# Context squares summed by a tree of GpSimd adds, and six row buffers for the first frames' residual

## The chip, the cores and the metric

The kernel runs on the 8 cores of one Trainium2 chip. Each core works alone on its share; nothing is exchanged. The metric is the device time of the slowest core in microseconds (us), median of several executions.

## What is computed

One layer of a streaming encoder: a pre-RMSNorm and one input projection whose columns feed stick-breaking attention (8 heads of 128) and a gated convolution, each with its own output norm, then an output projection with a residual add, and a gated FFN with another. Prompt streams (2 x 4096 frames) and sample streams (8 x 64 frames on caches of 4096) go through the same weights.

```
def rmsnorm(x, g):
    xf = x.astype(jnp.float32)
    y = xf * lax.rsqrt(jnp.mean(xf * xf, axis=-1, keepdims=True) + EPS) * g.astype(jnp.float32)
...
    hn = rmsnorm(x, g_norm1)
    proj = hn @ w_in
...
    mix = jnp.concatenate([rmsnorm(o_attn, g_attn_out), rmsnorm(o_conv, g_conv_out)], axis=-1)
    x = x + mix @ w_out
    h2 = rmsnorm(x, g_norm2)
    x = x + (jax.nn.silu(h2 @ w_gate) * (h2 @ w_up)) @ w_down
```

The change touches two places: the mean of `xf * xf` of the first norm, over the 2048 features of every frame, and the rows `x` to which `mix @ w_out` is added for the core's first 512 frames.

## The kernel before

Matrices lie with features on the 128 partitions and frames along the free axis, so a block of 128 frames is 128 x 16 x 128: 16 chunks of features. Everything is written out by hand for the five engines' queues, tied by semaphores; the order of work on each engine is fixed when the kernel is built.

**Context stage** (`a_sp`, `a_pool`, `a_pe`, `a_act`, `a_dve`, the first 625 us). 33 blocks of context frames, numbered `a` (`NP = 33`, block 28 has 64 frames), are read, normed and projected to keys and values. The work is a list of jobs `J`: for each tile of four blocks 8 key jobs (16 matmuls of 512 columns each) and then 8 value jobs (16 matmuls each); tile t begins at job 16t. After every key job one more matmul of 512 columns sums the squares of the keys (`key_sums`, L726). The table `ev`, filled by `put(J, what, a)`, hangs five events of each block on jobs:

- `sq`: ScalarE squares the whole block into `xsq` in bf16 (L957), at the end of its job J;
- `ss`: TensorE sums the squares over all 2048 features (`sums`, L719): 16 matmuls of 128 columns with a matrix of ones, accumulated in `pX1`, at the start of job J;
- `r`: ScalarE takes Ln (L962) and Exp (L967) of the sum, at the start of its job J;
- `h0`, `h1`: VectorE multiplies the first and last 8 chunks by the factor and the gain into `hT` (L1146, 8 instructions each, both inputs in SBUF), behind the key norm (`norm`, L1166 and L1168, whose first input is in PSUM) of the job before.

Per block `a` from 8 on, `sq` is at job 4a - 18, `ss` and `r` at 4a - 16, `h0` at 4a - 15, `h1` at 4a - 14. After `h1` of block a, SyncE's queue loads block a + 2 (`load_x`, L443) into the buffer that became free. A key job may begin only when the norm of the job three before has emptied its PSUM bank (`s_kn`); the first key job of a tile waits until `h1` of all its blocks is done. GpSimd only copies the core's own frames once per tile (L556) and issues weight loads.

**Middle stage** (`m_*`, about 625 to 1340 us). Iteration by iteration, TensorE weaves attention units with matmuls of other groups: convolution projections, then the output projection of the first 512 frames (groups `("op", mo)`, mo = 0 to 15, L913), then gates and ups of the FFN. For each `mo`, `add_rows(mo)` on VectorE (L1270) adds the row block `xn[mo % 4]`, loaded from `x_ownT`, to the PSUM sum in place; ScalarE's `residual` reads it twice (L1047, L1052); SyncE then stores it to `x_keep` (L535) and, three blocks ahead, issues `load_x(mo + 3)` (L517), which waits until the store of block mo - 1 has ended and ScalarE has read it. Both DMAs, and the loads of K and V (L507, L508), stand in SyncE's one queue. The PSUM banks of the groups are two, so two groups after a late `add_rows` TensorE stops, and the attention unit's VectorE work stands behind `add_rows` as well.

**Rear stage** (`r_*`): output projection of the other 576 frames with five row buffers, the rest of the FFN, the down projection.

## Time and profile before

| | us |
|---|---|
| median of 3 runs | 2216.52 (2214.97 to 2219.85) |
| the profiled execution, own time | 2206.91 |
| its span (slowest core, core 3) | 2205.4 |
| spans of cores 0 to 7 | 2204.9, 2188.4, 2194.9, 2205.4, 2186.0, 2200.0, 2203.6, 2191.5 |
| TensorE busy on core 3 | 2099.0 (95%) |
| VectorE, ScalarE, GpSimd busy | 918.6, 852.3, 295.1 |

Busy shares are averages over stages with different limits; the windows below cut the span by stage. "Idle before <-releaser" names what ended an engine's idle time. Spans on GpSimd are rough.

### The profile page before, as it was taken

What the parts mean: (1) busy time and instruction counts of PE and PEld (TensorE: products, weight loads), DVE (VectorE), ACT (ScalarE), POOL (GpSimd) and SP (SyncE); (2) the same over time, 40 slices, a digit from 0 to 9 for tenths busy, and PEclk for the clock granted to TensorE, in tenths of its full rate; (3) what the DMA queues carried; (4) which work ended last, traced back from release to release, by engine and by line L of the source; (5) the groups of instructions that cost most, each with busy time, mean ns of one, the idle gap of its engine ahead of it and who ended that gap; (6) DMA issues with size and microseconds to landing.
All of it is one profiled execution on the core that took longest, in us unless ns stands there. A gap on an engine that the chain in (4) does not pass through costs nothing.

```text
span 2205.4 us, 39992 instructions; the slowest of 8 cores (2186.0 to 2205.4 us)
## 1 busy us (share of the span) xinstructions
PE 2099.0 (95%) x13665; PEld 1244.3 (56%) x13665; DVE 918.6 (42%) x2091; ACT 852.3 (39%) x1561; POOL 295.1 (13%) x426
## 2 busy tenths in 40 slices
PE   5799999999999999798999999899999999999999
PEld 4344444444666566443444446677776666666666
DVE  3344343341146667756777765433333333100000
ACT  3354544443466666567777763311111011000000
POOL 1000000000012222332222223311110000000000
PEclk9899999999999999999999999999999999999999
DMA  9743434436459897698898767877795532444551
GB/s 189 179 136 114 123 110 130 119 92 126 92 83 146 140 157 121 116 183 172 134 170 134 139 115 146 197 134 135 136 155 106 92 70 39 121 116 120 140 126 45
DMA packets 117973, 281.00 MB, mean 127 GB/s; under 512 B 16272, under 2 KB 53520, under 8 KB 111120
## 3 DMA queue, kind: packets, MB, share of 16 engines
q0 software_dynamic: 41664, 157.30, 42.0%
q1 hardware_dynamic: 76112, 121.14, 21.0%
q8 instruction: 115, 1.88, 0.4%
q14 instruction: 82, 0.67, 0.1%
HBM read 392.15 MB, written 43.53 MB: 198 GB/s over the span
## 4 chain that ended last, share of the span: by engine, by line
PE 81%; DMA 10%; DVE 3%; issue 3%; ACT 2%; SPq 0%; POOL 0%; DVEq 0%; ACTq 0%; POOLq 0%
PE pS L1567 10%; PE bk L1579 10%; PE bk L783 10%; PE pS L778 9%; PE pS L1597 8%; PE bk L923 7%; PE bk L1597 7%; PE bk L898 6%; DMA x_keep<-reg 4%; PE pS L791 3%; DMA reg<-ckT 2%; PE pS L811 2%; DMA reg<-x_ctx 2%; PE bk L719 1%; PE bk L838 1%
## 5 line engine op out<-in xcount | busy, mean ns | idle before, releaser
L1567 PE MATMUL pS<-hown,big 128*128 128x288 bf16 (+1 forms) x1664 | 246.6, 302 | 5.0 <-ACT hown L1605 5.0
L1579 PE MATMUL bk<-hown,big 128*128 128x288 bf16 (+1 forms) x1664 | 245.6, 301 | 0.0
L778 PE MATMUL pS<-mix,reg 128*128 128x512 bf16 x976 | 224.4, 382 | 4.3 <-DVE reg L1168 4.3
L783 PE MATMUL bk<-reg,mix 128*128 128x512 bf16 x1024 | 228.0, 382 | 0.0
L1567 PEld LDWEIGHTS pS<-hown,big 128*128 128x128 bf16 x1664 | 163.4, 98 | 71.1 <-issue 5.2
L1621 ACT ACTIVATE big<-big 128x288 f32<-128x288 f32 (+1 forms) x104 | 48.9, 471 | 398.1 <-DVE big L1664 388.9
L1579 PEld LDWEIGHTS bk<-hown,big 128*128 128x128 bf16 x1664 | 163.3, 98 | 65.5
L923 PE MATMUL bk<-hown 128*128 128x512 bf16 x752 | 185.8, 379 | 0.0
L1325 DVE SCALAR_TENSOR_TENSOR reg<-reg 128x512 bf16<-128x512 bf16 (+3 forms) x209 | 137.4, 658 | 93.5 <-ACT reg L1088 93.5
L1597 PE MATMUL pS<-reg,mix 128*128 128x288 bf16 x1408 | 175.1, 286 | 0.0
L1088 ACT ACTIVATE reg<-pS 128x1024 bf16<-128x1024 f32 (+3 forms) x209 | 171.1, 819 | 3.5 <-PE pS L814 1.8
L783 PEld LDWEIGHTS bk<-reg,mix 128*128 128x128 bf16 x1024 | 100.4, 99 | 119.1 <-issue 3.6
L1106 ACT ACTIVATE reg<-bk 128x512 bf16<-128x512 f32 (+3 forms) x209 | 104.0, 498 | 160.8 <-PE bk L838 152.2
L778 PEld LDWEIGHTS pS<-mix,reg 128*128 128x128 bf16 x976 | 95.3, 98 | 118.6 <-issue 8.4
L1597 PEld LDWEIGHTS pS<-reg,mix 128*128 128x128 bf16 x1408 | 137.8, 98 | 37.7
L1146 DVE SCALAR_TENSOR_TENSOR mix<-reg,g1Ts 128x128 bf16<-128x128 f32 x480 | 129.5, 345 | 66.9 <-ACT reg L967 66.7
L1597 PE MATMUL bk<-reg,mix 128*128 128x512 bf16 x704 | 154.6, 379 | 0.0
L898 PE MATMUL bk<-hown,reg 128*128 128x390 bf16 (+1 forms) x768 | 138.9, 321 | 0.0
L1338 DVE TENSOR_TENSOR big<-reg 128x1024 bf16<-128x1024 bf16 (+3 forms) x209 | 118.6, 568 | 25.4 <-ACT reg L1106 18.7
L1664 DVE TENSOR_TENSOR big<-pS,big 128x288 f32<-128x288 f32 (+1 forms) x104 | 51.3, 494 | 185.9 <-PE pS L1567 172.8
L1166 DVE SCALAR_TENSOR_TENSOR reg<-pS,gkTs,big 128x128 f32<-128x128 f32 x64 | 22.5, 351 | 233.6 <-ACT big L985 210.1
L923 PEld LDWEIGHTS bk<-hown 128*128 128x128 bf16 x752 | 72.5, 98 | 79.2 <-issue 0.3
(168 smaller groups left out, 2787.2 us busy)
## 6 DMA issues: line engine op xcount, KB each, us to landing
reg<-x_ctx SPq DMA_DIRECT2D x30, 1024.0 KB, 5.9
big<-w_gatec POOLq DMA_DIRECT2D x44, 512.0 KB, 6.5
big<-w_upc POOLq DMA_DIRECT2D x44, 512.0 KB, 8.6
mix<-w_downc POOLq DMA_DIRECT2D x16, 1408.0 KB, 10.7
reg<-w_inc POOLq DMA_DIRECT2D x32, 512.0 KB, 12.5
reg<-w_outc POOLq DMA_DIRECT2D x32, 512.0 KB, 10.1
hown<-w_upc POOLq DMA_DIRECT2D x28, 512.0 KB, 7.0
reg<-k_keep SPq DMA_DIRECT2D x48, 256.0 KB, 6.6
```

The costliest lines, as they stand in the source:

```text
L778: ins = pe.matmul(out[:, :w_], lhsT=wk[a][:, k, :], rhs=hT[t % 2][:, k, :w_] if t < 8 else hown[:, k, 1040:1104], start=k == 0, stop=k == 15)
L783: ins = pe.matmul(out[:R, :], lhsT=lhs, rhs=wv[half][:, k, :], start=k == 0, stop=k == 15)
L898: ins = pe.matmul(out[:, :n], lhsT=lhs, rhs=hown[:, m, T0:T0 + n], start=m == 0, stop=m == 15)
L923: ins = pe.matmul(out[:, :], lhsT=lhs, rhs=hb0[:, m, :], start=m == 0, stop=m == 15)
L1088: act.activation(out=ef[it % 4][:, 0:3:2, c0:512], in_=pS[it % 2][:, :, c0:512], func=AF.Exp).then_inc(s_E, 1)
L1106: act.activation(out=rr[ui % 2][:, c0:512], in_=pR[:, c0:512], func=AF.Exp).then_inc(s_R, 1)
L1146: ins = dve.scalar_tensor_tensor(out=dst, in0=xs[slot(a)][:, k, :n], scalar=g1T[:, k:k + 1], in1=rbx[a % 2][:, :n], op0=ALU.mult, op1=ALU. ...
L1325: dve.scalar_tensor_tensor(out=e[:, 1, c0:512], in0=e[:, 0, c0:512], scalar=1.0, in1=e[:, 2, c0:512], op0=ALU.add, op1=ALU.mult).then_inc( ...
L1338: dve.tensor_tensor(out=wt[ui % 3][:, :, c0:512], in0=ef[ui % 4][:, 0:2, c0:512], in1=rr[ui % 2][:, c0:512].unsqueeze(1).to_broadcast([128 ...
L1567: ins = pe.matmul(pA[k % 2][:, :n], lhsT=wg[f % 3][:, kc, :], rhs=rhs, start=kc == 0, stop=kc == 15)
L1579: ins = pe.matmul(pC[k % 2][:, :n], lhsT=wu[f % 3][:, kc, :], rhs=rhs, start=kc == 0, stop=kc == 15)
L1597: ins = pe.matmul(pS[ct][:, :n], lhsT=wd[mo % 3][:, f, :], rhs=rhs, start=f == 0, stop=f == NF - 1)
```

## The change

**Sums of the squares.** For blocks 8 to 32 GpSimd now adds the 16 chunks of squares to one (`tree`): an add of 1024 elements a partition (chunks 0 to 7 with 8 to 15, bf16 in, fp32 out to `fold`), then 512, 256 and 128 in fp32. The fp32 sum is split in a bf16 high part (a cast) and a low part (a subtraction), and TensorE's `sums` becomes two matmuls of 128 columns. `sq` moves to job 4a - 19, `ss` and `r` to 4a - 15; `h0` and `h1` keep their jobs. ScalarE's next `sq` waits for the first add of the tree instead of TensorE's sums. `fold` and the parts lie in `big`, where the queries are written only later. Blocks 0 to 7 stay as they were.

**Row buffers.** `xn` has six buffers instead of four. The first six loads are issued together, the last two of them behind a wait for the last sample output (`s_of`), whose scratch they overlay; later, `load_x(mo + 5)` stands where `load_x(mo + 3)` stood. The rear stage's row semaphores are shared with these, and its counts are changed to match.

```
-            put(4 * a - 18, "sq", a)
-            put(4 * a - 16, "ss", a)
-            put(4 * a - 16, "r", a)
+            put(4 * a - 19, "sq", a)
+            put(4 * a - 15, "ss", a)
+            put(4 * a - 15, "r", a)
             put(4 * a - 15, "h0", a)
             put(4 * a - 14, "h1", a)
...
-        xn = [regf[:, 4096 + i * 1024:5120 + i * 1024].bitcast(F32) for i in range(4)]
+        xn = [regf[:, b:b + 1024].bitcast(F32) for b in (4096, 5120, 6144, 7168, 11392, 12416)]
...
-                if mo < 4:
+                if mo < 6:
                     sp.wait_ge(s_O, unit_at[None, 2, 0] + 1)
+                    if mo >= 4:
+                        sp.wait_ge(s_of, 1)
                 else:
-                    sp.wait_ge(s_xs[mo % 4], 16 * (mo // 4))
-                    sp.wait_ge(s_x2, mo - 3)
+                    sp.wait_ge(s_xk[mo % 6], 16 * (mo // 6))
+                    sp.wait_ge(s_x2, mo - 5)
...
-                        if 4 <= mo + 3 < 16:
-                            load_x(mo + 3)
+                        if 6 <= mo + 5 < 16:
+                            load_x(mo + 5)
...
+            def tree(a):
+                n, b, s = cols(a), a - 8, a % 2
+                pool.wait_ge(s_xq, a + 1)
+                if b >= 1:
+                    pool.wait_ge(s_hl, b)
+                pool.tensor_tensor(out=fold[:, :, :n], in0=xsq[:, 0:8, :n], in1=xsq[:, 8:16, :n], op=ALU.add).then_inc(s_tr, 1)
+                for j, k in ((1, 4), (2, 2), (3, 1)):
+                    pool.wait_ge(s_tr, 5 * b + j)
+                    pool.tensor_tensor(out=fold[:, 0:k, :n], in0=fold[:, 0:k, :n], in1=fold[:, k:2 * k, :n], op=ALU.add).then_inc(s_tr, 1)
...
+                pool.tensor_copy(out=fold_hi[s][:, :n], in_=fold[:, 0, :n]).then_inc(s_tr, 1)
+                pool.wait_ge(s_tr, 5 * b + 5)
+                pool.tensor_tensor(out=fold_lo[s][:, :n], in0=fold[:, 0, :n], in1=fold_hi[s][:, :n], op=ALU.subtract).then_inc(s_hl, 1)
...
+                if a >= 8:
+                    out = pX1[:, (a % 4) * 128:(a % 4) * 128 + n]
+                    pe.wait_ge(s_hl, a - 7)
+                    pe.matmul(out, lhsT=onesb[:, :], rhs=fold_hi[a % 2][:, :n], start=True, stop=False)
+                    pe.matmul(out, lhsT=onesb[:, :], rhs=fold_lo[a % 2][:, :n], start=False, stop=True).then_inc(s_ss, 1)
+                    return
...
-                    if a >= 1:
+                    if a >= 9:
+                        act.wait_ge(s_tr, 5 * (a - 9) + 1)
+                    elif a >= 1:
                         act.wait_ge(s_ss, a)
```

TensorE's queue at the start of the second tile (job 16), before: the 16 matmuls of block 8 stand ahead of the first key job.

```order
L783 MATMUL bk_24<-reg,mix 128x512 x16
L719 MATMUL bk_22<-reg,onesbs 128x128 x16
L778 MATMUL pS_26<-mix,reg 128x512 x16
L778 MATMUL pS_25<-mix,reg 128x512 x8
L726 MATMUL pS_26<-reg,onesbs 128x512
```

The same place in the changed kernel:

```order
L815 MATMUL bk_24<-reg,mix 128x512 x16
L810 MATMUL pS_26<-mix,reg 128x512 x16
L747 MATMUL bk_22<-big,onesbs 128x128
L748 MATMUL bk_22<-big,onesbs 128x128
L810 MATMUL pS_25<-mix,reg 128x512 x8
L758 MATMUL pS_26<-reg,onesbs 128x512
```

Two matmuls stand one job later in place of the sixteen.

ScalarE's queue there, before (L962 and L967 are `r` of block 8, L957 is `sq` of block 9, L974 the squares of a key job):

```order
L1005 ACTIVATE big<-bk_24 128x4x128
L962 ACTIVATE reg<-bk_22 128x128
L967 ACTIVATE reg<-reg 128x128
L974 ACTIVATE reg<-pS_26 128x512
L981 ACTIVATE big<-pS_26 128x512
L985 ACTIVATE big<-big 128x512
L974 ACTIVATE reg<-pS_25 128x512
L981 ACTIVATE big<-bk_21 128x512
L985 ACTIVATE big<-big 128x512
L974 ACTIVATE reg<-pS_25 128x512
L957 ACTIVATE reg<-reg 128x2048
```

In the changed kernel (`r` is L996 and L1001, `sq` is L991, key squares L1008):

```order
L1039 ACTIVATE big<-bk_24 128x4x128
L1008 ACTIVATE reg<-pS_26 128x512
L996 ACTIVATE reg<-bk_22 128x128
L1001 ACTIVATE reg<-reg 128x128
L1015 ACTIVATE big<-pS_26 128x512
L1019 ACTIVATE big<-big 128x512
L1008 ACTIVATE reg<-pS_25 128x512
L991 ACTIVATE reg<-reg 128x2048
```

`r` of block 8 moved behind one key job, and `sq` of block 9 ahead of one, so both now fall in one job.

GpSimd's queue in the context stage, changed kernel (before, these places hold nothing but the copy to `hown`):

```order
L582 COPY hown<-mix 128x16x130
L565 TENSOR_TENSOR big<-reg 128x1024
L568 TENSOR_TENSOR big<-big 128x512
L568 TENSOR_TENSOR big<-big 128x256
L568 TENSOR_TENSOR big<-big 128x128
L572 CAST big<-big 128x128
L574 TENSOR_TENSOR big<-big 128x128
L582 COPY hown<-mix 128x16x130
```

The six instructions of block 8's tree came in between the first two copies; four trees stand between later copies.

## Rows read from the trace of the kernel before

**Rows 1.** Page: busy us (share of the span) xinstructions, by engine.
```profile
PE 2099.0 (95%) x13665; PEld 1244.3 (56%) x13665; DVE 918.6 (42%) x2091; ACT 852.3 (39%) x1561; POOL 295.1 (13%) x426
```

**Rows 2.** Windows: start:end, length, busy (count) per engine, PEclk, DMA share, GB/s.
```profile
200.00:260.00 60.00, 60.00 (x326) 28.86 (x325) 24.64 (x80) 30.75 (x48) 1.92 (x1) 1.00 0.40 121
```

**Rows 3.** Timeline, tile boundary: start, length, engine, line, operation.
```profile
176.32 1.90 ACT L957 ACTIVATE reg<-reg 128x2048 bf16<-128x2048 f32 x1
178.48 1.05 PE L719 MATMUL bk<-reg,onesbs 128*128 128x128 bf16 x16
179.37 5.34 PE L778 MATMUL pS<-mix,reg 128*128 128x512 bf16 x24
```

**Rows 4.** Chain of waits: four value jobs before that boundary (start, length).
```profile
164.71 13.81 PE bk L783 x64
```

**Rows 5.** GpSimd's groups by shape: count, busy us, mean ns.
```profile
L707 POOL TENSOR_TENSOR big<-big 128x512 f32<-128x512 f32 x28 | 35.3, 1260 | 106.3 <-ACT big L1080 106.3
L556 POOL COPY hown<-mix 128x2080 bf16<-128x2080 bf16 x8 | 15.4, 1922 | 459.9 <-DVE mix L1146 459.9
```

**Rows 6.** Timeline, GpSimd: two dependent adds in a row.
```profile
898.27 0.72 POOL L636 TENSOR_TENSOR reg<-reg 128x256 f32<-128x256 f32 x1
899.13 0.59 POOL L638 TENSOR_TENSOR reg<-reg 128x128 f32<-128x128 f32 x1
```

**Rows 7.** Timeline: VectorE instructions beside a GpSimd add, and one alone.
```profile
696.53 0.28 DVE L1325 SCALAR_TENSOR_TENSOR reg<-reg 128x128 bf16<-128x128 bf16 x1
...
944.15 1.26 POOL L648 TENSOR_TENSOR big<-big 128x512 f32<-128x512 f32 x1 [3.44 <-ACT big L1052]
944.66 0.69 DVE L1270 TENSOR_TENSOR reg<-bk,reg 128x512 f32<-128x512 f32 x1 [1.51 <-PE bk L913]
...
947.38 1.26 POOL L648 TENSOR_TENSOR big<-big 128x512 f32<-128x512 f32 x1 [1.45 <-ACT big L1052]
947.54 1.25 DVE L1325 SCALAR_TENSOR_TENSOR reg<-reg 128x128 bf16<-128x128 bf16 x1 [0.39 <-ACT reg L1088]
```

**Rows 8.** Timeline, second tile's key jobs on VectorE, SyncE and ScalarE.
```profile
130.72 2.18 DVE L1146 SCALAR_TENSOR_TENSOR mix<-reg,g1Ts 128x128 bf16<-128x128 f32 x8
132.97 0.33 SPq L443 DMA_DIRECT2D reg<-x_ctx  x1
133.79 0.74 DVE L1168 SCALAR_TENSOR_TENSOR reg<-pS,gkTs,big 128x512 bf16<-128x512 f32 x1
137.93 0.60 ACT L974 ACTIVATE reg<-pS 128x512 bf16<-128x512 f32 x1 [0.35 <-PE pS L778]
```

**Rows 9.** Timeline before the second tile; load issue, value eviction, factor, normed block.
```profile
107.31 0.33 SPq L443 DMA_DIRECT2D reg<-x_ctx  x1
110.04 0.60 ACT L1005 ACTIVATE big<-bk 128x512 bf16<-128x512 f32 x1 [1.06 <-PE bk L783]
111.77 4.29 DVE L1146 SCALAR_TENSOR_TENSOR mix<-reg,g1Ts 128x128 bf16<-128x128 f32 x16 [4.61 <-ACT reg L967]
117.70 1.05 PE L719 MATMUL bk<-reg,onesbs 128*128 128x128 bf16 x16
```

**Rows 10.** Line L443, window 107 to 108: landing of that load.
```profile
DMA to landing us min/median/max: 5.0/5.0/5.0
```

**Rows 11.** Windows by output block; columns as in Rows 2.
```profile
958.50:965.50 7.00, 5.85 (x34) 2.90 (x33) 1.86 (x6) 3.26 (x7) 2.01 (x3) 1.00 1.04 217
965.50:971.20 5.70, 3.58 (x11) 1.53 (x12) 3.71 (x8) 3.85 (x6) 1.26 (x1) 0.70 1.00 175
985.50:994.30 8.80, 6.02 (x28) 2.52 (x26) 2.27 (x4) 3.54 (x6) 1.38 (x1) 1.00 0.92 179
994.30:1001.50 7.20, 4.54 (x11) 1.61 (x12) 4.47 (x8) 4.07 (x6) 1.38 (x1) 0.54 0.84 226
```

**Rows 12.** Waits of VectorE, 920 to 1060 us, core 3: total, times, longest.
```profile
DVE reg L1270 <- DMA reg<-x_ownT: 13.8, 4, 6.4
```

**Rows 13.** Chain of waits: the load that released L1270 at 994 us.
```profile
980.60 13.56 DMA reg<-x_ownT
```

More of the change, by code:

```diff
@@ L525, in m_sp @@
                 if it == NEAR + 3:
-                    for mo in range(4):
+                    for mo in range(6):
                         load_x(mo)
@@ L553, in a_pool @@
                     pool.dma_start(out=wv[i][:, j * 8:(j + 1) * 8, :], in_=d["w_v"][i][:, j * 8:(j + 1) * 8, :]).then_inc(s_wv[2 * i + j], 16)
+            def tree(a):
[7 more added lines that the diff above has]
+                    pool.tensor_tensor(out=fold[:, 0:k, :n], in0=fold[:, 0:k, :n], in1=fold[:, k:2 * k, :n], op=ALU.add).then_inc(s_tr, 1)
+                pool.wait_ge(s_tr, 5 * b + 4)
+                if b >= 2:
+                    pool.wait_ge(s_ss, a - 1)
+                pool.tensor_copy(out=fold_hi[s][:, :n], in_=fold[:, 0, :n]).then_inc(s_tr, 1)
+                pool.wait_ge(s_tr, 5 * b + 5)
+                pool.tensor_tensor(out=fold_lo[s][:, :n], in0=fold[:, 0, :n], in1=fold_hi[s][:, :n], op=ALU.subtract).then_inc(s_hl, 1)
+            a = 8
             for t in range(8):
+                while a < NP and a <= 4 * t + 4:
+                    tree(a)
+                    a += 1
                 pool.wait_ge(s_h, upto[t])
@@ L1267, in add_rows @@
             def add_rows(mo):
-                dve.wait_ge(s_xn[mo % 4], 16 * (mo // 4 + 1))
+                dve.wait_ge(s_xo[mo % 6], 16 * (mo // 6 + 1))
                 dve.wait_ge(s_G, gi["op", mo] + 1)
-                dve.tensor_tensor(out=xn[mo % 4], in0=pX[gi["op", mo] % 2][:, :], in1=xn[mo % 4], op=ALU.add).then_inc(s_xa, 1)
+                dve.tensor_tensor(out=xn[mo % 6], in0=pX[gi["op", mo] % 2][:, :], in1=xn[mo % 6], op=ALU.add).then_inc(s_xa, 1)
             def gate(f):
@@ L1290, in product @@
                 if f == 8:
-                    for i in range(4):
-                        dve.wait_ge(s_xs[i], 16 * 4)
+                    for i in range(6):
+                        dve.wait_ge(s_xk[i], 16 * ((15 - i) // 6 + 1))
                 dve.tensor_tensor(out=aT0[:, f, :], in0=sun, in1=tgn, op=ALU.mult).then_inc(s_at, 1)
@@ L1430, in rear_parts @@
     k_last = {f: max(k for k, (g, ct) in enumerate(ks) if g == f) for f in range(NF)}
-    s_xo = [sem(f"xo{i}") for i in range(5)]; s_xk = [sem(f"xk{i}") for i in range(5)]
     s_A = sem("A"); s_C = sem("C"); s_u = sem("u"); s_v = sem("v"); s_wv = sem("wv"); s_x1 = sem("x1")
@@ L1436, in rear_parts @@
     s_D = sem("D"); s_y = sem("y")
-    rows = [(NM - 1 - i) // 5 + 1 for i in range(5)]
+    near = [(NM - 1 - i) // 6 + 1 for i in range(6)]
+    rows = [near[i] + (NM - 1 - i) // 5 + 1 for i in range(5)] + near[5:]
     gates = [(F1 - 1 - i) // 3 + 1 for i in range(3)]
@@ L1461, in r_sp @@
                 load_x(mo + 4)
-        for i in range(5):
+        for i in range(6):
             sp.wait_ge(s_xk[i], 16 * rows[i])
-        for i in range(4):
-            sp.wait_ge(s_xs[i], 16 * 4)
         sp.wait_ge(s_U, NK)
@@ L1511, in r_pool @@
             if ct == 1:
-                pool.wait_ge(s_xo[mo % 5], 16 * (mo // 5 + 1))
+                pool.wait_ge(s_xo[mo % 5], 16 * (near[mo % 5] + mo // 5 + 1))
             pool.wait_ge(s_wv, j + 1)
```

21 lines of the change are left out of this document (12 added, 9 removed).

## The prediction

> **What bounds the kernel now.** First the page: TensorE is busy 95% of the span, every other engine under half [rows 1]. What it does not have to do, or waits for less, should show in the time. Then the windows, one per tile of the context stage: from 200 to 260 us TensorE has work all 60.00 of 60.00 us at full clock, while ScalarE has 30.75, VectorE 24.64, GpSimd 1.92 [rows 2]. There TensorE's queue is the path. Then the timeline at a tile boundary for what one block's sums cost, the waits of VectorE and the windows around the output projection of the first frames. These windows show TensorE idle and, after it, at a lower clock [rows 11], and the longest waits there are for rows from `x_ownT` [rows 12].
>
> **Sums: what is removed.** Four value jobs end at 164.71 + 13.81 = 178.52 [rows 4], and the next key job starts at 179.37 [rows 3]. Between them stand block 12's 16 matmuls: 0.85 us, 0.053 each. (Their own row's 1.05 us overlaps its neighbours.) Two of them stay, 0.11 us, so a block gives 0.75 us. Blocks 8 to 32 without 28 are 24; block 28, half as wide, gives by its width 0.37. The last, block 32, stands before the sample tile's short key jobs, which wait for VectorE anyway; I count 0.3 for it. Sum 23 x 0.75 + 0.37 + 0.3 = 17.9 us.
>
> **Sums: what is added on GpSimd.** An add of 512 takes 1.26 us [rows 5], one of 256 takes 0.72 [rows 6]: 2.11 ns an element between them, so 1024 elements take 2.34 (estimate). No row has a two-input operation that reads bf16; a bf16 copy runs at 0.92 ns an element [rows 5], so I see no sign that bf16 is slow. From below the first add can't be under 1.26; from above, two passes would be 4.7. A dependent add starts 0.86 us after the one before of 0.72 [rows 6], so each step costs 0.14 more. Cast of 128: 0.12 to 0.59, take 0.30. Tree: 2.48 + 1.40 + 0.86 + 0.73 + 0.44 + 0.73 = 6.6 us. Room: the squares start 0.35 + 0.60 after a job's end, behind a key eviction [rows 8], and last 1.90 [rows 3]; three jobs later the sums are due. Value jobs are 13.81 / 4 = 3.45 long [rows 4], key jobs 0.22 more for their key sum. So the tree has 10.4 - 2.5 (up to 11.0 - 2.9) = about 8 us. It fits by 1.3 us, if nobody stops it. Its time is then hidden behind TensorE's own jobs. `r` one job later costs nothing: with sums of 0.11 us it is through before the key norm that VectorE does ahead of `h0`.
>
> **Sums: the new collision.** A VectorE instruction with both inputs in SBUF that normally takes 0.28 us took 1.25 beside a GpSimd add: add 947.38 to 948.64, VectorE ended 948.79. One that reads PSUM and SBUF took its 0.69 in the middle of another add [rows 7]. So the two engines take turns on SBUF inputs, and the waiting one stands the whole instruction out. `h0` and `h1` read two SBUF inputs, and the tree runs exactly then.
>
> The Trainium skill (SBUF — State Buffer, Who interferes with whom) says the same: such an instruction and a GpSimd one that reads SBUF share a port pair, and the second waits out the first. By that rule, the trace agrees; without it the sum below would be 6 us better.
>
> In the key half of a tile `h1` of one block falls into the tree of the next: before, it runs 130.72 to 132.90 [rows 8]; now five adds and casts (3.5 us by the durations above, about 2.9 if each lets go 0.12 before its recorded end) are let in between its 8 instructions. `h1` ends 3.0 to 3.6 later. Two things are behind it. The key norm after it, done at 134.53, is needed by key job 21, which could start at 137.93 - 0.35 = 137.58 before [rows 8] and 0.75 less now: slack 2.3. TensorE stops 0.6 to 1.3 us there. And SyncE issues the next load after `h1` [rows 8]; the second such load of a tile then lands up to 2 us after ScalarE wants to square it, and that tree misses its sums by 0 to 0.6. The value half is free: VectorE has only `h0` and `h1` there and is done before the tree. Sum 0.6 to 1.9 per tile, six tiles: 4 to 11 us, take 6.
>
> **Sums: the start.** Block 8's squares move to job 13. Its load is issued at 107.31 [rows 9] and lands 5.0 later [rows 10], 112.3, while ScalarE is free at 110.64 [rows 9]. ScalarE's queue stops, and block 7's factor stands behind: 112.3 + 1.9, then at most 1.1 for the factor (110.64 to 111.77 before) and 4.29 of VectorE [rows 9]: block 7 is ready at 119.6 instead of 116.06. The second tile's first key job, which could start at 117.7 without the old sums [rows 9], starts 1.9 later. Cost 1.9 us. Net of the part: 17.9 - 6 - 1.9 = 10 us.
>
> **Row buffers.** Four waits for `x_ownT` last 13.8 us, the longest 6.4 [rows 12]; that one ends a load of 13.56 us [rows 13]. TensorE is idle 1.15 + 2.12 us around the one and 2.78 + 2.66 around the other, together 8.7 [rows 11]. In the windows at granted clock 0.70 and 0.54, between the levels of 2.4 and 1.2 GHz, 8.1 us of busy time do about 4 us less work. So 12.7 us hang on it on core 3. A load is now used two output blocks later; blocks come every 5.7 to 8.8 us [rows 11], so it has 12 us more, against a longest wait of 6.4: the wait goes. SyncE's own waits, for the store of block mo - 1, stay where they are in its queue, so the K and V loads behind them don't move; at the start it waits for the last sample output and issues two more loads, hidden behind the scaling of the convolution half. What is late next is the DMA itself: its share in these windows is 0.84 to 1.04 [rows 11]. I take 11 of the 12.7, between 5 and 13.
>
> **Sum.** 10 + 11 = 21 us. Profiled execution: 2206.9 to 2185.9. It lies 9.6 under the median of the runs; the same amount off the median gives 2195.5.
>
> **Rivals.**
> - *The turn-taking costs nothing.* GpSimd's trees slip through, and both parts give everything: 17.9 - 1.9 + 13 = 29, 2187.5. For it: slack of 2.3 and 1.3 us. Against: the 1.25 us row.
> - *One part gives nothing.* Either a busy DMA queue only moves the row wait to weights or K and V loads (part two nothing, 2206), or the stalls are 2.7 us a tile and more (part one nothing, 2206). For it: DMA shares near 1; margins under 1 us. Against: the same windows, DMA share 0.4 in the context stage, and rows wait alone in the list.
> - *The tree misses its place in every block, and the kernel is slower.* If the first add takes two passes, 4.7 us, the tree is 9.0 and with turns 10 us against 8: TensorE stops 2 us at each of 25 blocks. 50 - 17.9 + 1.9 - 11 = 23 us slower, 2239.5. It decides from a tree of 9.2 us on (1.2 us a block eats both gains). Against: copy and add rows give no second pass.
>
>   The Trainium skill (Perfetto Trace Analysis, GPSIMD Engine Instruction) holds GpSimd's recorded lengths for unreliable, and tells to time by the spacing of starts. By recorded lengths alone the tree would be 5.8 us; by spacing 6.6, which is what the sum uses.
> - *The adds run but `sums` stays the path*, since two matmuls with a wait cost as much as sixteen: excluded by the 0.11, unless the wait binds, which is the rival above.
>
> **Chances.** The forecast 0.55 (2187 to 2204), all of the gain 0.15, one part nothing 0.22, slower 0.08. The range leaves out the slower case and the edge of the first rival: 2184 to 2209. A measurement can tell about 0.2%, 4.4 us, from no change. Of the third case some 0.06 ends within that. Faster 0.86, same 0.06, slower 0.08.
>
> **What would show it.** Context windows: a tile every 57.7 us plus its stall, instead of 60.8 (118.6 to 179.4 [rows 3, 9]); the line of `sums` at two matmuls, its wait for GpSimd at zero in the value half; a wait of TensorE for VectorE's key norm about 1 us once a tile; L1146's counterpart stretched in the key half; a ScalarE wait for `x_ctx` near 111 us. Output projection: no `x_ownT` among VectorE's waits, granted clock 1.00 from 930 to 1000 us. Wrong would be: a first add above 3 us, TensorE waiting for GpSimd in most blocks, or the row wait replaced by another of the same length.

## The result, and the profile after

| | before | changed |
|---|---|---|
| median, first comparison (8 runs each) | 2217.04 | 2208.36 |
| ratio of undisturbed runs, 95% interval | | 0.9958 [0.9939, 0.9976] |
| the profiled execution, own time | 2206.91 | 2202.53 |
| ratio again, on chips A and C of the experiments | 0.9997 [0.9985, 1.0009] (A) | 0.998 [0.9936, 1.0025] (A), 0.9948 [0.9928, 0.9968] (C) |

Now and then a die runs at a clearly lower clock (a mean down to 0.81), whatever the kernel; such runs are left out of all ratios. The change makes the kernel 8.7 us faster where 21 were forecast. The direction held, and so, by less than 1 us, did the range of 2184 to 2209, which took in the rival that one part gives nothing; the size did not.

The page of the changed kernel, busy time by engine (it answers to [rows 1]):

```profile
PE 2103.4 (96%) x13315; PEld 1234.4 (56%) x13315; DVE 942.0 (43%) x2091; ACT 851.1 (39%) x1561; POOL 433.1 (20%) x576
```

TensorE issues 350 matmuls fewer, GpSimd is busy 138 us more. Spans by core, and the mean granted clock:

```profile
core 0: 2168.6 us, clock 0.987
...
core 3: 2189.7 us, clock 0.984
core 4: 2199.3 us, clock 0.977
...
core 6: 2200.9 us, clock 0.974
...
die 0 (median of its cores): 2178.3 us, clock 0.987
die 1 (median of its cores): 2193.3 us, clock 0.977
```

The median of die 0 was 2199.9 us before (from the spans of cores 0 to 3), so that die gained 21.6 us and the other 2.4. That is not yet an explanation, since cores 4 to 7 show a lower clock. I therefore read stage by stage, each stage from the first matmul of one line to the first of the next, on all eight cores (us; the ranges go from lowest to highest, the lists by core):

| kernel | first stage (to the first query matmul), mean | output-projection stage (first L945 or its counterpart to the first gate matmul) |
|---|---|---|
| before | 556.3 to 561.0, 558.4 | 108.5 to 116.6 |
| changed, die 0 | 544.6 to 549.2, 546.9 | 103.9, 110.2, 105.7, 115.8 |
| changed, die 1 | 549.0 to 558.4, 553.4 | 116.6, 105.4, 105.0, 102.9 |

**Part one works as a whole.** The windows of core 0 over a tile (columns as in [rows 2]) and the timeline of the sums of one block:

```profile
200.00:260.00 60.00, 60.00 (x286) 27.45 (x284) 30.25 (x85) 32.77 (x51) 24.68 (x25) 1.00 0.44 132
```
```profile
178.72 3.62 PE L810 MATMUL pS<-mix,reg 128*128 128x512 bf16 x16
182.18 0.22 PE L747 MATMUL bk<-big,onesbs 128*128 128x128 bf16 x1
182.23 0.22 PE L748 MATMUL bk<-big,onesbs 128*128 128x128 bf16 x1
182.29 1.89 PE L810 MATMUL pS<-mix,reg 128*128 128x512 bf16 x8
```

The two matmuls stand between key jobs without a gap, where 16 stood [rows 3]. The next tile begins at 236.15, so a tile lasts 57.4 us in place of 60.8. On GpSimd the tree of a block that runs while VectorE is idle looks like this (core 6, timeline), and the groups by shape give the means:

```profile
164.59 2.12 POOL L565 TENSOR_TENSOR big<-reg 128x1024 f32<-128x1024 bf16 x1 [7.59 <-ACT reg L991]
166.85 2.73 POOL L568 TENSOR_TENSOR big<-big 128x512 f32<-128x512 f32 x3
169.78 0.29 POOL L572 CAST big<-big 128x128 bf16<-128x128 f32 x1 [0.19 <-POOL big L568]
170.22 0.43 POOL L574 TENSOR_TENSOR big<-big 128x128 bf16<-128x128 f32 x1
```
```profile
L565 POOL TENSOR_TENSOR big<-reg 128x1024 f32<-128x1024 bf16 x24 | 52.8, 2198 | 255.5 <-ACT reg L991 255.5
```

The first add takes 2.12 alone and 2.20 on average (2.34 estimated), the tree 170.65 - 164.59 = 6.06 us (6.6 predicted; beside VectorE it takes about that, 114.53 to 121.16 on this core). TensorE's waits in the first stage, core 6 (total, times, longest):

```profile
PE pS L810 <- DVE mix L1180: 5.0, 1, 5.0
...
PE pS L810 <- DVE big L1208: 2.4, 2, 1.4
...
PE bk L747 <- POOL big L574: 1.5, 1, 1.5
```

TensorE waits for GpSimd once: for the sums of block 32, the last, which stand among the short jobs of the sample tile. It never stops for the key norm in the full tiles. But it stops once before the second tile, for `h1` of block 7: 5.0 to 7.3 us on the eight cores.

**Part two does not.** Waits on core 3, 880 to 1040 us of TensorE, and of VectorE for the rows (it was 13.8, 4, 6.4 in [rows 12]):

```profile
PE pS L843 <- DMA reg<-v_keep: 11.3, 2, 8.1
```

VectorE's wait for `x_ownT` is 2.1 us on core 3 (up to 5.4 on the others). In its place attention waits for a load of V. The windows of core 3 around it:

```profile
920.00:940.00 20.00, 19.98 (x106) 9.62 (x105) 12.27 (x23) 15.56 (x30) 5.61 (x7) 1.00 0.93 183
940.00:960.00 20.00, 19.81 (x106) 9.61 (x104) 14.18 (x25) 16.63 (x30) 8.31 (x10) 1.00 0.97 177
960.00:980.00 20.00, 20.00 (x99) 9.28 (x98) 13.96 (x24) 15.43 (x26) 6.16 (x7) 1.00 0.85 165
980.00:1000.00 20.00, 14.20 (x83) 7.09 (x81) 10.41 (x19) 13.04 (x28) 6.75 (x7) 1.00 0.90 184
1000.00:1020.00 20.00, 9.89 (x39) 4.25 (x40) 7.01 (x13) 7.64 (x13) 1.26 (x1) 0.66 0.90 172
```

The DMA engines are 85 to 97% busy at 165 to 184 GB/s, and after the stop TensorE runs at a granted clock of 0.66, between 2.4 and 1.2 GHz. The K and V loads of the stage land late, and that is where the 11 us went on this core. That is "the row wait replaced by another of the same length", which the prediction had named as a sign of being wrong.

### The profile page after: what moved, and what is told of

It reads as the page before. It is cut to its first block, busy times and chain, and to the rows that moved or that the text cites. A ratio compares the mean times of both kernels' runs of the same rounds, so it can differ in the third digit from the quotient of the medians.

```text
span 2200.9 us, 39663 instructions; the slowest of 8 cores (2168.6 to 2200.9 us)
## 1 busy us (share of the span) xinstructions
PE 2103.4 (96%) x13315; PEld 1234.4 (56%) x13315; DVE 942.0 (43%) x2091; ACT 851.1 (39%) x1561; POOL 433.1 (20%) x576
## 4 chain that ended last, share of the span: by engine, by line
PE 83%; DMA 7%; DVE 4%; issue 3%; ACT 3%; POOL 0%; SPq 0%; DVEq 0%; ACTq 0%; POOLq 0%
PE pS L1599 11%; PE bk L1611 11%; PE bk L815 9%; PE pS L810 9%; PE pS L1629 8%; PE bk L955 8%; PE bk L930 7%; PE bk L1629 7%; DMA x_keep<-reg 3%; PE pS L823 3%; PE pS L843 2%; DMA reg<-x_ctx 2%; DMA reg<-x_ownT 2%; PE bk L870 1%; PE bk L877 1%
## 5 line engine op out<-in xcount | busy, mean ns | idle before, releaser
L1599 PE MATMUL pS<-hown,big 128*128 128x288 bf16 (+1 forms) x1664 | 251.3, 306 | 4.1 <-ACT hown L1637 4.1
L1611 PE MATMUL bk<-hown,big 128*128 128x288 bf16 (+1 forms) x1664 | 250.9, 305 | 0.0
L810 PE MATMUL pS<-mix,reg 128*128 128x512 bf16 x976 | 231.1, 390 | 10.4 <-DVE reg L1202 5.4
L815 PE MATMUL bk<-reg,mix 128*128 128x512 bf16 x1024 | 233.5, 389 | 0.0
L1180 DVE SCALAR_TENSOR_TENSOR mix<-reg,g1Ts 128x128 bf16<-128x128 f32 x480 | 152.4, 391 | 93.5 <-ACT reg L1001 93.3
L815 PEld LDWEIGHTS bk<-reg,mix 128*128 128x128 bf16 x1024 | 101.5, 100 | 123.3 <-issue 20.5
L1629 PE MATMUL bk<-reg,mix 128*128 128x512 bf16 x704 | 154.6, 379 | 0.0
L1629 PEld LDWEIGHTS bk<-reg,mix 128*128 128x128 bf16 x704 | 68.8, 98 | 80.1
```

Source lines behind the costliest of these rows:

```text
L810: ins = pe.matmul(out[:, :w_], lhsT=wk[a][:, k, :], rhs=hT[t % 2][:, k, :w_] if t < 8 else hown[:, k, 1040:1104], start=k == 0, stop=k == 15)
L815: ins = pe.matmul(out[:R, :], lhsT=lhs, rhs=wv[half][:, k, :], start=k == 0, stop=k == 15)
L1180: ins = dve.scalar_tensor_tensor(out=dst, in0=xs[slot(a)][:, k, :n], scalar=g1T[:, k:k + 1], in1=rbx[a % 2][:, :n], op0=ALU.mult, op1=ALU. ...
L1599: ins = pe.matmul(pA[k % 2][:, :n], lhsT=wg[f % 3][:, kc, :], rhs=rhs, start=kc == 0, stop=kc == 15)
L1611: ins = pe.matmul(pC[k % 2][:, :n], lhsT=wu[f % 3][:, kc, :], rhs=rhs, start=kc == 0, stop=kc == 15)
L1629: ins = pe.matmul(pS[ct][:, :n], lhsT=wd[mo % 3][:, f, :], rhs=rhs, start=f == 0, stop=f == NF - 1)
```

## The experiments

Stage times below are read as in the table above. "V wait" is TensorE's wait for `v_keep` at L843's counterpart, "row wait" VectorE's for `x_ownT`. The experiments ran on four more chips, A to D. The ratios are to the kernel before on the same chip; stage times and waits come from one profiled execution each, and where kernels of different chips are compared by them, 2 us are within what one kernel shows (the changed kernel's first stage: 544.4 to 546.1 us on average in the five kernels of chips A to C that have it unchanged).

### Before and changed again, each part alone (chip A)

`before_again` and `after_again` are the two kernels unchanged. `only_tree` has the changed first stage and four row buffers; `only_rows` has the six row buffers and the old sums:

```diff
-        xn = [regf[:, b:b + 1024].bitcast(F32) for b in (4096, 5120, 6144, 7168, 11392, 12416)]
+        xn = [regf[:, b:b + 1024].bitcast(F32) for b in (4096, 5120, 6144, 7168)]
```

> The kernel before, unchanged, for its clock and its stages on this chip. Theory A (the lower clock of cores 4 to 7 belongs to the chip, not to the change): granted clock of cores 4 to 7 is about 0.977 here as well, and their rear stage (first to last instruction of the FFN and down projection, code that the change does not touch) takes 790 us. Theory B (the change brings the lower clock): 0.987 on all eight cores, rear stage 780 to 782 us, ratio 1.00.

> The changed kernel, unchanged, on the same chip. Theory A: its clock on each die equals that of the kernel before here, and the ratio is 0.990 or lower (the 21 us that cores 0 to 3 gained in the first comparison reach the slowest core). Theory B: cores 4 to 7 at 0.975 to 0.978, cores 0 to 3 at 0.985 to 0.987, ratio 0.994 to 0.998.

> The tree of GpSimd adds alone; the first frames' rows keep four buffers. My working: 10 us less than before, ratio 0.9955. Theory B, if the tree brings the lower clock: cores 4 to 7 at 0.977, ratio 0.998 to 1.003 with cores 0 to 3 some 10 us shorter than before. One stop of TensorE before the second tile of 5 to 7 us as in the changed kernel.

> Six row buffers alone, sums as before. My working: 11 us less than before, ratio 0.995, from a shorter stage of the output projection (105 us from its first matmul to the first gate instead of 109 to 117) and no wait for x_ownT above 5 us. If the tree is what lowers the clock, all cores stay at 0.987 here. If the wait only moves to the K and V loads, the stage stays at 110 to 117 us on some cores and TensorE waits for v_keep there.

| kernel | ratio | first stage, mean | output-projection stage, cores 0 to 7 |
|---|---|---|---|
| before_again | 0.9997 [0.9985, 1.0009] | 556.0 | 115.4, 111.4, 113.0, 111.9, 114.3, 111.2, 111.6, 109.7 |
| only_tree | 0.9946 [0.992, 0.9973] | 544.9 | 115.5, 114.2, 118.3, 111.1, 113.5, 112.1, 109.6, 115.3 |
| only_rows | 0.9995 [0.9984, 1.0006] | 556.3 | 115.6, 103.4, 115.9, 104.8, 114.1, 107.3, 116.4, 108.6 |
| after_again | 0.998 [0.9936, 1.0025] | 546.1 | 107.0, 116.9, 115.9, 108.8, 105.6, 116.0, 107.1, 116.1 |

The tree alone gives the 11 us (0.9946). The six buffers alone give nothing (0.9995): on half of the cores the stage falls to 103 to 109 us, on the other half it stays at 114 to 117, at or above the 110 to 115 of the kernel before. On average over the eight cores it goes from 112.3 to 110.8 us, and the spans, averaged over cores and executions, from 2193.4 to 2191.8. So it is not only that the slowest core decides: most of what one core gains, its neighbour loses. The slow cores are those that wait for V: cores 0, 2, 4 and 6 of `only_rows` wait 13.2, 10.0, 11.5 and 10.1 us, and cores 1, 2, 5, 7 of `after_again` 8.4, 13.2, 12.1, 13.8. With four buffers no core waits for V. In both kernels it is one core of each pair 0-1, 2-3, 4-5, 6-7 that loses, and in all eight pairs it is the core that entered the stage first, by 2.1 to 6.5 us. Why the first one loses was not tested.

Of the clock this chip tells less. The lower one did not stay with cores 4 to 7: one execution of `after_again` had cores 6 and 7, two had cores 0 and 1 as well, at 0.961 to 0.976, and these three took 2212 to 2220 us, six others 2190 to 2196; one of `only_tree`, which its ratio leaves out, had cores 4 to 7 at 0.968 to 0.979 (2217 us). None of `before_again` or `only_rows` did. That is why the interval of `after_again` is so wide; its six others alone are at about 0.995 of the kernel before.

### Why V comes late: fewer bytes, or another queue (chip B)

Two theories: the transfers themselves are the bound of the stage, or V's loads stand in SyncE's queue behind the row stores. `light_weights` takes 4.4 MB of weight loads away and touches nothing else (its steps from 6 on compute with stale weights):

```diff
-                pool.dma_start(out=wo[wo_slot[i]], in_=d["w_outc"][i % 16]).then_inc(s_wo[wo_slot[i]], 16)
+                P = 16 if 6 <= i < 16 else 128
+                pool.dma_start(out=wo[wo_slot[i]][0:P], in_=d["w_outc"][i % 16][0:P]).then_inc(s_wo[wo_slot[i]], 16)
```

> The changed kernel, in which the loads of the output projection's weights from step 6 on bring 16 of 128 partitions (10 loads of 64 KB in place of 512 KB; those steps compute with stale weights). SyncE's queue, its order and every wait are untouched. What is in dispute is why the output-projection stage (first output-projection matmul to first gate matmul) kept one core of each pair (0-1, 2-3, 4-5, 6-7) at 114 to 117 us, with TensorE waiting 8 to 14 us for a load of V, while the other core went down to 103 to 108. Theory S, the transfers as such are the bound (the windows of that stage show the DMA engines 95 to 104% busy at only 150 to 220 GB/s, and one core of a pair gains what the other loses): with 4.4 MB fewer, all eight cores come to 100 to 106 us and the waits for V fall below 2 us; the kernel's time falls by 8 to 12 us against the changed kernel (ratio to the kernel before 0.990 to 0.992). Theory Q, the V loads stand in SyncE's queue behind the row stores that wait for their sums: nothing in that queue changes, so four cores stay at 113 to 117 with V waits of 8 us and more, and the time stays (ratio 0.995).

`rows_act` gives the row stores to ScalarE's queue:

```diff
-                        sp.dma_start(out=d["x_keep"][mo][:, 0:512], in_=xn[mo % 6]).then_inc(s_xk[mo % 6], 16)
...
+                act.dma_start(out=d["x_keep"][mo][:, 0:512], in_=xn[mo % 6]).then_inc(s_xk[mo % 6], 16)
                 act.activation(out=hb0[:, mo, :], in_=xn[mo % 6], func=AF.Copy, scale=g2T[:, mo:mo + 1]).then_inc(s_hb, 1)
```

> The changed kernel, in which ScalarE issues the store of a finished row of x itself, just ahead of its own first read of the row, in place of SyncE; the bytes are the same. Theory Q (V loads held up behind the row stores in SyncE's queue): K and V are issued as soon as their slot is free and land sooner; all cores at 103 to 107 us for the stage, V waits below 2 us, 8 to 10 us less than the changed kernel (ratio to the kernel before 0.991). Theory S (the transfers of the two cores of a pair together are the bound): one core of each pair stays at 113 to 117 us; ratio 0.995 to 0.996. ScalarE issues 16 more instructions in the stage, at most 1 us, at its 70% load not on the path.

`light_weights`: ratio 0.9897 [0.9877, 0.9916], and the stage takes 103.1 to 103.6 us on all eight cores; the largest V wait left is 1.0 us. The DMA issues of core 3 over the stage (count, KB each, median us from issue to landing), first of the changed kernel, then of this one:

```profile
DMA packets 8375, 19.46 MB, mean 171 GB/s; under 512 B 1185, under 2 KB 1185, under 8 KB 8364
...
x_keep<-reg SPq DMA_DIRECT2D x16, 256.0 KB, 13.4
reg<-x_ownT SPq DMA_DIRECT2D x10, 256.0 KB, 8.6
...
reg<-v_keep SPq DMA_DIRECT2D x8, 256.0 KB, 13.6
```
```profile
DMA packets 7339, 15.01 MB, mean 144 GB/s; under 512 B 1191, under 2 KB 1191, under 8 KB 7328
...
x_keep<-reg SPq DMA_DIRECT2D x16, 256.0 KB, 3.2
reg<-x_ownT SPq DMA_DIRECT2D x10, 256.0 KB, 4.5
...
reg<-v_keep SPq DMA_DIRECT2D x8, 256.0 KB, 5.7
```

A quarter fewer bytes, and the same V load in the same place of the same queue lands in 5.7 us in place of 13.6. So it is how full the transfers are that makes the loads late; with them out of the way the stage is 103 us of work for TensorE. It would be wrong to read a fixed limit from this: 19.5 MB at the 177 GB/s of the window with a share of 0.97 would be 110 us, yet core 0 of the changed kernel moved 18.9 MB in its 103.9 us, at 182 GB/s, with this window in it:

```profile
980.00:1000.00 20.00, 17.40 (x100) 8.63 (x99) 13.89 (x27) 14.00 (x31) 7.32 (x9) 1.00 1.00 231
```

And in `two_sums` below cores 2 and 3, a pair, both take 103.3 us with 19.1 and 18.8 MB.

`rows_act`: ratio 0.9939 [0.9922, 0.9957]; stage 112.7, 113.8, 103.7, 110.2, 107.2, 110.3, 110.8, 113.8; V waits up to 8.4 us on seven cores. The queue has at most a small part in it: the slowest stage is 3 us shorter than the 117 of `after_again`, but the V waits stay, and the ratio can't be told from the changed kernel's 0.9948 (chip C).

### What the tree costs (chip B; two_sums and after_more chip C)

`tree_late` begins the tree with block 12 and leaves blocks 8 to 11 as before. `dense_sums` keeps the whole tree and has TensorE issue 16 matmuls per block all the same. `two_sums` takes the matmuls away without a tree: the kernel before with six row buffers, its sums from block 8 on made of 2 of 16 chunks.

```diff
-            put(4 * a - 19, "sq", a)
-            put(4 * a - 15, "ss", a)
-            put(4 * a - 15, "r", a)
+            put(4 * a - (19 if a >= 12 else 18), "sq", a)
+            put(4 * a - (15 if a >= 12 else 16), "ss", a)
+            put(4 * a - (15 if a >= 12 else 16), "r", a)
...
-            a = 8
+            a = 12
```
```diff
+                    for k in range(8):
+                        pe.matmul(out, lhsT=onesb[:, :], rhs=fold_hi[a % 2][:, :n], start=True, stop=False)
+                        ins = pe.matmul(out, lhsT=onesb[:, :], rhs=fold_lo[a % 2][:, :n], start=False, stop=True)
```
```diff
-                for k in range(16):
+                for k in range(16) if a < 8 else (0, 15):
```

> The changed kernel, in which the tree of sums begins with block 12 in place of block 8; blocks 8 to 11 have their 16 matmuls and their old place in the order. In the changed kernel TensorE stands 5.0 to 7.3 us before its second tile, waiting for block 7's second product, and runs at half clock behind it. Theory T (the first tree lies beside block 7's work and block 8's sums come a job later, and that costs the stop): the stop goes back to what it was before (below 2 us) and the half-clock stretch shrinks; 4 blocks of 0.75 us are given back; the first stage (to the first query matmul) comes to 540 to 545 us against 543 to 549, 2 to 4 us less in all. Rival (the stop belongs to the late loads of the start, whichever way the sums are made): the stage is 3 us longer than the changed kernel's, 546 to 552.

> The changed kernel, in which TensorE multiplies each pair of the tree's results 8 times over, so that it issues 16 matmuls per block as before (each pair starts the sum anew, so that the result is the same), while GpSimd does the whole tree. The changed kernel shows in all of its runs on the first chip, and in some executions on this one, a granted clock of 0.96 to 0.98 on a die in stages whose code is untouched, which the kernel before shows in none. Theory G (GpSimd's work beside the others lowers the clock): some executions again have a die at 0.96 to 0.98 and take 2212 to 2225 us. Theory D (the shorter first stage with TensorE never idle does it, the 14 matmuls being work with hardly any new data): no execution with such a die, clocks at 0.984 to 0.991 as before. In either case the first stage is 13 to 18 us longer than in the changed kernel, back at 556 to 562 us, and fast undisturbed runs lie at 2205 to 2212, ratio 1.000 to 1.003.

> The kernel before with six row buffers, in which the sum of squares of the blocks from 8 on is made of 2 of the 16 chunks (14 matmuls per block left out, so the sums there are too small) at its old place in the order, with no tree on GpSimd. It takes the matmuls away without the tree, and so prices what the tree gives back. The first stage took 552 to 561 us before. If the sums on the path are worth the 17.9 us that were predicted and nothing else stands behind them, the stage comes to 535 to 543 us; the changed kernel's 543 to 549 then holds 6 to 8 us that the tree costs, of which 5 to 7 are the stop before the second tile. If instead another wait takes up part of the room (a late load, a key norm), the stage stays at 544 to 549 as in the changed kernel, and the tree itself costs nothing. Clock: where the dense TensorE brings the granted clock of 0.96 to 0.98 of some executions (theory D), it can show here too; where GpSimd's adds do (theory G), it can't. Kernel: 2190 to 2195 us, ratio 0.992 to 0.995.

> The changed kernel once more, beside the others on one chip. Ratio 0.995 to 0.996 with 2190 to 2196 us in undisturbed executions; first stage 543 to 549 us, four of the eight cores, one of each pair, at 114 to 117 us in the output-projection stage. If the lower clock of a die is the chip's, it shows on all executions here or on none.

| kernel | ratio | first stage, mean (lowest to highest) |
|---|---|---|
| dense_sums | 1.0047 [1.0027, 1.0066] | 564.5 (561.6 to 567.1) |
| tree_late | 0.9919 [0.989, 0.9948] | 541.5 (537.0 to 545.5) |
| two_sums | 0.9911 [0.9894, 0.9929] | 538.8 (535.5 to 542.7) |
| after_more | 0.9948 [0.9928, 0.9968] | 544.4 (541.5 to 549.9) |

`two_sums` against the two kernels before: 538.8 against 556.0 and 558.4, so the sums on the path were worth 17 to 20 us. On the same chip the changed kernel takes 5.6 us more than `two_sums`: that is what the tree costs. With the tree from block 12 on it is 541.5 us (544.7 and 545.8 in `rows_act` and `light_weights` with the whole tree, on the same chip; 541.2 in `late_rows_act` below, on the chip of `two_sums`). That is some 2.5 us more than `two_sums`, and 4 blocks of 0.75 us given back are 3.0. So in the full tiles the tree costs nothing that these averages could show; the cost lies at the start. `dense_sums` lands 2.5 us above the range of its expectation and loses against the kernel before: a tree without the gain is a plain loss.

The timeline of core 6 at that start, the kernel before first: `h0` and `h1` of block 7 on VectorE, and the second tile's first key job.

```profile
110.14 4.29 DVE L1146 SCALAR_TENSOR_TENSOR mix<-reg,g1Ts 128x128 bf16<-128x128 f32 x16 [3.51 <-ACT reg L967]
...
116.96 5.34 PE L778 MATMUL pS<-mix,reg 128*128 128x512 bf16 x24
```

The changed kernel, same core. Block 8's squares wait for their load, block 7's factor behind them, and then block 8's tree runs beside block 7's `h0` and `h1`:

```profile
112.47 1.91 ACT L991 ACTIVATE reg<-reg 128x2048 bf16<-128x2048 f32 x1 [1.70 <-DMA reg<-x_ctx]
...
114.53 2.12 POOL L565 TENSOR_TENSOR big<-reg 128x1024 f32<-128x1024 bf16 x1 [69.49 <-ACT reg L991]
...
115.05 7.56 DVE L1180 SCALAR_TENSOR_TENSOR mix<-reg,g1Ts 128x128 bf16<-128x128 f32 x16 [8.74 <-ACT reg L1001]
...
116.80 3.10 POOL L568 TENSOR_TENSOR big<-big 128x512 f32<-128x512 f32 x3
...
122.87 4.97 PE L810 MATMUL pS<-mix,reg 128*128 128x512 bf16 x16 [4.99 <-DVE mix L1180]
```

VectorE's 16 instructions take 7.56 us in place of 4.29, and the first key job starts 5.9 us later. (Of these 5.9, 1.8 lie before the change can act: block 7's own sums start at 109.92 here and at 108.15 before.) Behind the stop its 16 matmuls take 4.97 us where 3.62 is usual, at a granted clock of 0.73 from 123 to 128 us, between 2.4 and 1.2 GHz. In `tree_late` no core has this wait among its waits.

### Towards a better version (chip C), and whether the old row wait had the same cause (chip D)

`late_rows_act` joins `tree_late` and `rows_act`. `late_gates_early` also loads the first gate and up weights ahead:

```diff
                     for i in range(3, 6):
                         load_wo(i)
+                    load_gate(0)
+                    load_up(0)
+                    load_gate(1)
...
                 if it == when["op", 12] + 1:
-                    load_gate(0)
-                    load_up(0)
+                    load_up(1)
                 if it == when["op", 14] + 1:
-                    load_gate(1)
-                    load_up(1)
                     load_gate(2)
```

> The tree from block 12 on, and the finished rows of x stored by ScalarE's queue: the two edits together. Alone the first gave a first stage of 537 to 546 us (4 us less than the changed kernel), the second an output-projection stage of 104 to 114 us in place of 103 to 117. If they add: 2181 to 2187 us, ratio 0.990 to 0.992; if the shorter first stage only meets a fuller pair of cores later (the transfers of the two cores are the bound of the later stage whatever comes before), 2186 to 2190, ratio 0.993.

> The same, and GpSimd loads the first two gate weights and the first up weight (3 of 0.5 MB) right behind the output projection's first six weights, in a stretch in which the DMA engines are 50 to 60% busy, in place of steps 12 and 14 of the output projection, where they are 95 to 104% busy. Theory S (the bytes in the stage are the bound; with 4.4 of some 24 MB left out all cores took 103 us): 1.5 MB fewer in the stage's second half take the V waits away on most cores: all cores at 103 to 109 us, ratio 0.988 to 0.990, 2177 to 2182 us. Rival (the early loads delay the output projection's own weights, or the bytes only move the waits to the rows): the stage stays at up to 114 us and TensorE waits for w_outc or x_ownT; ratio as the kernel without it.

`late_rows_act`: 0.9917 [0.9895, 0.9938], first stage 541.2 on average, output-projection stage 103.3 to 113.7. `late_gates_early`: 0.9941 [0.9925, 0.9957]; stage up to 118.5 us with V waits of 11.3 to 14.7 on the slow cores. My expectation called these bytes "fewer in the stage's second half", but on core 1 these loads are issued at 893 to 894 us, where the stage begins, land some 20 us later, and find its first half as full (a DMA share of 1.04 from 900 to 920 us). The rival held, except that the wait was for V and not for rows or weights.

`before_light` is the kernel before, four buffers and all, with the edit of `light_weights`. `late_rows_act_four` is `late_rows_act` with four row buffers.

> The kernel before, with its four row buffers and all its sums on TensorE, in which the output projection's weight loads from step 6 on bring 16 of 128 partitions (those steps compute with stale weights). With six buffers the same edit brought the stage to 103.1 to 103.6 us on all cores, the median landing of a stored row from 11 to 13 us down to 3, of a loaded row from 8.3 to 8.8 down to 3.8 to 4.4. Theory S (the transfers of the two cores are the bound, and the four buffers' wait for a row was its sign): with four buffers too the waits for x_ownT fall below 3 us on each core and the stage comes to 103 to 105 on all cores; ratio to the kernel before 0.993 to 0.995 (2190 to 2194 us). Theory R (the four buffers' own round of store, sum and load is too long for the pace of the steps, as the prediction had it, and only six buffers free it): row waits of 8 us and more stay on most cores, stage 108 to 114, ratio 0.998 and above.

> The tree from block 12 on and the rows stored from ScalarE's queue, as in the fastest version so far (ratio 0.9917), but with four row buffers in place of six. If the buffers count for nothing while the transfers are the bound: ratio 0.991 to 0.993, waits for x_ownT back on the cores (5 to 13 us) in place of those for V, stage 109 to 116. If six buffers are worth something once the stores have a queue of their own: 3 to 8 us slower than with six, ratio 0.994 to 0.996.

`before_light`: ratio 0.9962 [0.9947, 0.9977]; the stage takes 102.3 to 103.7 us on all eight cores, and no row wait is left on any. Landing times on core 3, first of the kernel before (920 to 1022 us), then of this one:

```profile
x_keep<-reg SPq DMA_DIRECT2D x15, 256.0 KB, 9.9
reg<-x_ownT SPq DMA_DIRECT2D x12, 256.0 KB, 7.9
...
reg<-v_keep SPq DMA_DIRECT2D x7, 256.0 KB, 11.8
```
```profile
x_keep<-reg SPq DMA_DIRECT2D x16, 256.0 KB, 3.4
reg<-x_ownT SPq DMA_DIRECT2D x12, 256.0 KB, 4.6
...
reg<-v_keep SPq DMA_DIRECT2D x8, 256.0 KB, 6.4
```

Four buffers are enough once the transfers aren't full. The row wait of the kernel before was therefore a sign of the same full transfers. Two more buffers take that wait away, but rows and V then land later still on this core (13.4, 8.6 and 13.6 us in the changed kernel).

`late_rows_act_four`: 0.9946 [0.9931, 0.9962]; row waits of 10.6 to 15.1 us on all cores, stage 113.1 to 118.0. With the tree late and the stores in a queue of their own, four buffers are some 6 us behind six (0.9946 against 0.9917, on different chips; the intervals overlap). That is the second reading of the expectation: once the stores have a queue of their own, six buffers seem to be worth something. Each of these edits shifts which load is late; none takes bytes away.

## Why the prediction was wrong, step by step

- **Sums removed, 17.9 us.** Right: 17 to 20 by `two_sums`, 57.4 us a tile (57.7 predicted).
- **The tree, 6.6 us in a room of 8.** Right: 6.06 alone and 6.6 beside VectorE. TensorE waits for it 1.5 us, once, at block 32; on chip A three cores, in two kernels, show a second wait of 0.3 to 0.5.
- **Turn-taking, 4 to 11, taken as 6.** Too high: nothing in the full tiles. The collision is there. The timeline of core 0, one key job free of the tree, then one beside it:

```profile
187.02 2.18 DVE L1180 SCALAR_TENSOR_TENSOR mix<-reg,g1Ts 128x128 bf16<-128x128 f32 x8
...
188.87 2.31 POOL L565 TENSOR_TENSOR big<-reg 128x1024 f32<-128x1024 bf16 x1 [6.29 <-ACT reg L991]
...
191.03 3.87 DVE L1180 SCALAR_TENSOR_TENSOR mix<-reg,g1Ts 128x128 bf16<-128x128 f32 x8
191.32 3.16 POOL L568 TENSOR_TENSOR big<-big 128x512 f32<-128x512 f32 x3
```

  But it lengthens `h1` by 1.7 us, not by the 3.0 to 3.6 of the prediction, and the slack of 2.3 takes that up. The prediction let five adds and casts in, each in whole. In the rows three adds meet `h1`: the first add of the tree is all but over when it starts, and the cast comes when it ends. Each of the three stretches one VectorE instruction to about its own length, and the next one passes in its usual time:

```profile
191.32 1.44 POOL L568 TENSOR_TENSOR big<-big 128x512 f32<-128x512 f32 x1
191.55 1.36 DVE L1180 SCALAR_TENSOR_TENSOR mix<-reg,g1Ts 128x128 bf16<-128x128 f32 x1
```

  The Trainium skill (SBUF — State Buffer, Who interferes with whom) has the engine that issues first hold the shared ports for its whole instruction. By that rule a long add costs VectorE most when it is already running as VectorE starts, as L565 at 114.53 above; the trace agrees: VectorE's first instruction behind it, at 115.05, takes 1.75 us, to 0.15 us after the add's end.
- **The start, 1.9 us.** Too low: 4.8 to 7.3 us of stop and a spell at the lower clock behind it. The prediction had block 8's late squares and the factor behind them, but left block 7's `h0` and `h1` at 4.29 us, though the same tree that it let in elsewhere runs beside them, and here no slack is left. The two wrong sizes partly cancel: 6 + 1.9 predicted, 5.6 measured. Part one came to 11 or 12 us by ratio (0.9946, 0.9948) with 10 predicted, by luck in its parts.
- **Row buffers, 11 us.** This is the step that failed: "the wait goes", and "the K and V loads behind them don't move". They don't move in the queue, but they land later: the wait became one for V on half of the cores, `only_rows` gives 0.9995 where 11 us were forecast, and `before_light` shows that the wait goes with four buffers too when the transfers are less full. It is the second rival in so many words ("a busy DMA queue only moves the row wait to weights or K and V loads"), given 0.22. Its evidence stood in [rows 11], shares of 0.84 to 1.04. The prediction named them as "what is late next" and then took 11 of 12.7 all the same, because rows wait alone in the list. A list of waits names the transfer that happens to be last, not the one that is in excess. The 12.7 themselves were a little high: 3.58 us at 0.70 and 4.54 at 0.54 lose 3.2 us, not 4.
- **One core for eight.** The 12.7 us were read on core 3. The six buffers help one core of a pair and set its neighbour back; the eight cores together gain 1.6 us of span.
- **The clock.** Not foreseen. Where it doesn't show, the change is worth 0.9948, 11.5 us; in the first comparison 8.7. In the profiled execution the lower clock of cores 4 to 7 (last section) decides which core is slowest: 2200.9 us on core 6, where cores 0 to 3 end at 2189.7. How much of the 8.7 it cost stays open, because the clocks of the kernel before are on record for its profiled execution only (0.987 to 0.991), and its other executions there, 2211 to 2220 us, were slower than on all four later chips (2201 to 2208).

The order of expectations was wrong in one more way: the prediction put most of its doubt on the tree, whose part came out, and little on the buffers.

## What to carry to other kernels

When the DMA share of a stage stands near 1, look at its bytes before its waits: take some away, if only in a kernel with wrong results, and see which waits go; a buffer or a reordered queue mostly chooses who waits. Don't take the rate of such a window for a fixed limit. Check a stage gain on all cores and on their average, because one core's gain can be its neighbour's loss. Where new work on GpSimd runs beside VectorE, look for the one place without slack, here the boundary before the second tile: starting the tree four blocks later made the first stage 3 to 4 us shorter. `late_rows_act` (0.9917 [0.9895, 0.9938]) and `tree_late` (0.9919) are the fastest versions found with right results; against the change itself (0.9948) their intervals overlap.

## What was not expected of the hardware

- **DMA engines nearly always busy, at 165 to 231 GB/s per core.** All eight cores load at once, and in 20 us windows of the stage the DMA engines are 85 to 97% busy at 165 to 184 GB/s on core 3, and 92 to 100% busy at 169 to 231 on core 0. The Trainium skill (HBM Reference, Specifications (TRN2)) has two cores share one domain's bandwidth, about 358 GB/s a core. That two cores share something fits the runs: with six buffers one core of a pair gains and the other does not, in all four pairs in `only_rows` and `after_again`, though not in every pair of every kernel (cores 4 and 5 of `tree_late` take 114.3 and 114.7). The figure is not reached: in this stage, with its mix of loads and stores, the mean is 171 GB/s on core 3 and 182 on core 0. Which resource is full was not tested.
- **A milder drop of the clock, with TensorE never idle.** Core 6 of the changed kernel, a window in the first stage where core 0 of the same execution has 1.00, and inside it two narrow ones, of core 6 and of core 7:

```profile
160.00:180.00 20.00, 20.00 (x91) 8.89 (x90) 8.32 (x32) 8.24 (x11) 5.69 (x7) 0.94 0.47 148
...
162.00:164.00 2.00, 2.00 (x9) 0.86 (x8) 2.00 (x8) 2.00 (x2) 0.00 (x0) 0.81 0.61 150
...
162.00:164.00 2.00, 2.00 (x9) 0.87 (x8) 0.00 (x0) 1.19 (x2) 1.86 (x2) 0.81 0.66 205
```

  The 0.94 is thus a spell at 0.81, between 2.4 and 1.2 GHz, with 1.00 before 160 and after 168 us. The trace of this execution has 15 such spells on cores 4 and 5, 88 us in all, and 29 on cores 6 and 7, 159 us, each 4 to 10 us long; cores 0 to 3 have none, and the kernel before has none on any core. 159 us at 0.81 are 30 us of work less than at full clock (an estimate from these two numbers). The drop comes by pairs of cores, as it does on chip A.

  It shows later too, in code that the change doesn't touch: the gate and up stage at the rear takes 461.2 to 468.4 us on cores 4 to 7 and 455.8 to 457.8 on cores 0 to 3. It came in every execution of the change in the first comparison and in some on chip A, where `only_tree` had it too, and in none of `before_again` or `only_rows`. On chips B and C no kernel had it, `dense_sums` and `two_sums` included, and on chip D one execution of `before_light`, which has no tree, went down to 0.959 (2248.1 us). So neither GpSimd's adds nor the denser TensorE is shown to bring it; it stays open. Nor is it excluded that the kernel before had it on the first chip. 0.81 is also the lowest mean of a die named with the result, so the spells may be the same thing in a small dose.
